# Splitting a weight piece into its high and low part with one instruction each, in the expert loop

**Profile.** The page is one execution under the profiler, slowest core; times in us unless marked ns, Lnnn a source line. Parts: engine busy times, 40 slices in busy tenths (PEclk is TensorE's granted clock), DMA queues, the critical chain, the costliest instruction groups (busy, mean ns, idle before and its releaser), DMA issues.

```text
span 1204.4 us, 18179 instructions
## 1 busy us (share of the span) xinstructions
PE 1172.6 (97%) x5908; PEld 979.5 (81%) x5908; DVE 994.2 (83%) x1255; ACT 811.4 (67%) x1100; POOL 21.1 (2%) x21
## 2 busy tenths in 40 slices
PE   7998999998999999999999999999999999999996
PEld 7977888887987888888888888888888888888884
DVE  6787545556687898998999899899899899889988
ACT  4774434443585776876876786787687687778765
POOL 0001000001000000000000000000000000000001
PEclk8998999999999999999999999999999999999998
DMA  9844555443523698999999999899899999899930
GB/s 366 355 151 156 218 177 207 177 177 118 210 82 137 254 367 337 350 357 339 360 354 343 364 355 358 330 353 350 343 343 366 353 350 358 346 347 351 357 127 35
DMA packets 48400, 342.69 MB, mean 285 GB/s; under 512 B 5664, under 2 KB 5792, under 8 KB 7152
## 3 DMA queue, kind: packets, MB, share of 16 engines
q1 hardware_dynamic: 47376, 336.70, 73.5%
q0 software_dynamic: 992, 5.56, 1.3%
HBM read 341.18 MB, written 1.05 MB: 284 GB/s over the span
## 4 chain that ended last, share of the span: by engine, by line
PE 89%; DVE 5%; ACT 4%; issue 1%; DMA 1%; DVEq 0%; SPq 0%; ACTq 0%
PE bank L424 18%; PE bank L426 18%; PE bank L425 18%; PE bank L576 9%; PE bank L582 9%; PE bank L579 9%; PE bank L651 3%; PE bank L597 2%; PE bank L418 1%; DMA x<-x_d 1%; ACT whi L765 1%; ACT scr L870 1%; PE bank L657 1%; PE bank L656 1%; DVE wlo L1010 1%
## 5 line engine op out<-in xcount | busy, mean ns | idle before, releaser
L1372 DVE TENSOR_TENSOR wlo<-raw,whi 128x1024 fp32r<-128x1024 f32 x528 | 615.9, 1218 | 40.5 <-ACT whi L971 40.2
L971 ACT ACTIVATE whi<-raw 128x1024 fp32r<-128x1024 f32 x528 | 520.6, 1052 | 0.0
L424 PE MATMUL bank<-whi,ah 128*128 128x512 f32 (+1 forms) x976 | 381.4, 391 | 3.4 <-DVE al L1022 2.5
L426 PE MATMUL bank<-whi,al 128*128 128x512 f32 (+1 forms) x976 | 371.8, 381 | 0.0
L425 PE MATMUL bank<-wlo,ah 128*128 128x512 f32 (+1 forms) x976 | 371.5, 381 | 0.0
L424 PEld LDWEIGHTS bank<-whi,ah 128*128 128x128 f32 x976 | 185.0, 190 | 35.9 <-DVE al L1022 3.4
L426 PEld LDWEIGHTS bank<-whi,al 128*128 128x128 f32 x976 | 184.5, 189 | 35.4
L425 PEld LDWEIGHTS bank<-wlo,ah 128*128 128x128 f32 x976 | 185.2, 190 | 31.5
L1010 DVE TENSOR_TENSOR wlo<-raw,whi 128x1024 fp32r<-128x1024 f32 x110 | 130.5, 1221 | 26.7 <-ACT whi L765 25.7
L765 ACT ACTIVATE whi<-raw 128x1024 fp32r<-128x1024 f32 x114 | 115.5, 1057 | 23.2 <-PE bank L426 17.2
L576 PE MATMUL bank<-whi,hth 128*128 128x512 f32 x400 | 125.0, 394 | 0.3
(11 more groups left out here) (232 smaller groups left out, 1037.6 us busy)
## 6 DMA issues: line engine op xcount, KB each, us to landing
raw<-W SPq DMA_DIRECT2D x318, 1024.0 KB, 5.2
scr<-gb_d POOLq DMA_DIRECT2D x3, 1024.0 KB, 5.1
x<-x_d SPq DMA_DIRECT2D x2, 512.0 KB, 6.1
raw<-W SPq DMA_DIRECT2D x2, 512.0 KB, 8.3
scr<-wbd_d POOLq DMA_DIRECT2D x2, 512.0 KB, 6.6
x<-gb_d POOLq DMA_DIRECT2D x1, 1024.0 KB, 5.1
out_d<-acc SPq DMA_DIRECT2D x4, 256.0 KB, 2.0
rtab<-rt_d POOLq DMA_DIRECT2D x1, 228.0 KB, 2.9
```

Source lines behind the costliest of these rows:

```text
L424: nc.tensor.matmul(out, sh, mh, start=first, stop=False, skip_group_check=True)
L426: return nc.tensor.matmul(out, sl, mh, start=False, stop=last, skip_group_check=True)
L971: nc.scalar.activation(whi[:, q % SPLIT, h * HW:(h + 1) * HW], raw[:, q % RING, h * HW:(h + 1) * HW], ACT.Copy).then_inc(hi_rdy, 1)
L1372: V.tensor_tensor(wlo[:, q % SPLIT, h * HW:(h + 1) * HW], raw[:, q % RING, h * HW:(h + 1) * HW], whi[:, q % SPLIT, h * HW:(h + 1) * HW].bi ...
```

**Timings so far.**

| | before |
|---|---|
| median of 3 runs | 1209.49 us (1206.54 to 1209.62) |
| span of the profiled execution | 1204.4 us |
| TensorE matmuls busy | 1172.6 us, 97% |
| VectorE busy | 994.2 us, 83% |
| ScalarE busy | 811.4 us, 67% |
| chain that ended last | TensorE 89%, VectorE 5%, ScalarE 4%, waiting for nothing seen 1%, DMA 1% |

**Reference program.**

```python
def layer(x, l):
    x = layer_norm(ALPHA * x + hybrid_mixer(x, ...), ln1_g[l], ln1_b[l])
    ffn = swiglu(x, ...) if l % 2 == 0 else moe_swiglu(x, ...)
    return layer_norm(ALPHA * x + ffn, ln2_g[l], ln2_b[l])

def moe_swiglu(x, ...):          # per block of an expert's tokens
    h = silu(xb @ wg[e]) * (xb @ wu[e])
    y = (h @ wd[e]) * w[:, None] # added to the rows of its tokens
```

**Change tried.** In the expert loop the high part of a piece is one ScalarE instruction over 2,048 columns, which waits until both halves of its slot are free and adds 2 to its semaphore; the low part is one VectorE instruction over 2,048 columns in the same way. Work that stood between the two halves moves: in step `T_MID`, `high_h` and `low_h` of the last chunk go ahead of the piece; in step 1, `silu` and `make_h` of chunk 0 go behind it. TensorE still waits by halves.

```diff
@@ ScalarE
                     act.wait_ge(raw_in[q % RING], j * (16 * FFP // RING) + 16 * (q // RING + 1))
-                    for h in range(2):
-                        act.wait_ge(used, j * (2 * FFP) + (2 * (q - SPLIT) + h + 1))
-                        nc.scalar.activation(whi[:, q % SPLIT, h * HW:(h + 1) * HW],
-                                             raw[:, q % RING, h * HW:(h + 1) * HW], ACT.Copy).then_inc(hi_rdy, 1)
-                        if i == T_MID and h == 0:
-                            high_h(NCH - 1)
-                        if i == 1 and h == 0:
-                            silu(0)
+                    if i == T_MID:
+                        high_h(NCH - 1)
+                    act.wait_ge(used, j * (2 * FFP) + (2 * (q - SPLIT) + 2))
+                    nc.scalar.activation(whi[:, q % SPLIT, :], raw[:, q % RING, :], ACT.Copy).then_inc(hi_rdy, 2)
+                    if i == 1:
+                        silu(0)
@@ VectorE
                     q = STREAM + i + 2
-                    for h in range(2):
-                        dve.wait_ge(hi_rdy, j * (2 * FFP) + (2 * q + h + 1))
-                        V.tensor_tensor(wlo[:, q % SPLIT, h * HW:(h + 1) * HW], raw[:, q % RING, h * HW:(h + 1) * HW],
-                                        whi[:, q % SPLIT, h * HW:(h + 1) * HW].bitcast(F32),
-                                        ALU.subtract).then_inc(lo_rdy, 1)
-                        if i == T_MID and h == 0:
-                            low_h(NCH - 1)
-                        if i == 1 and h == 0:
-                            make_h(0)
+                    if i == T_MID:
+                        low_h(NCH - 1)
+                    dve.wait_ge(hi_rdy, j * (2 * FFP) + (2 * q + 2))
+                    V.tensor_tensor(wlo[:, q % SPLIT, :], raw[:, q % RING, :], whi[:, q % SPLIT, :].bitcast(F32),
+                                    ALU.subtract).then_inc(lo_rdy, 2)
+                    if i == 1:
+                        make_h(0)
```

**Forecast.** The prediction took TensorE to bound the expert loop. Seven passages at 3.4 us gave 24 us, the loop's ends perhaps 1.5 us; 1209.5 + 25 made about 1234 us, range 1219 to 1243 us.

**Effect.** Slower: a run takes 2.3% more time than it did.

| | before | after |
|---|---|---|
| median | 1208.04 us (1206.54 to 1209.62, 4 runs) | 1236.36 us (1234.95 to 1236.53, 4 runs) |
| span of the profiled execution | 1204.4 us | 1234.7 us |
| TensorE matmuls busy | 1172.6 us, 97% | 1181.6 us, 96% |
| VectorE busy | 994.2 us, 83% | 984.5 us, 80% |
| ScalarE busy | 811.4 us, 67% | 797.2 us, 65% |

The ratio is 1.0233 (95% interval 1.0219 to 1.0247): the change made the kernel 28.3 us slower.

A forecast was written before the change was run, and what follows sets the result against it.

The forecast's parts named there:

- What the change saves: Expert loop: a little fixed time on VectorE and ScalarE, not the limit; whole pieces 2.3 and 1.95 us; wins almost nothing.
- The size at a passage: Where one expert passes to the next: first matmul from 793.89 to about 795.8, third piece 3.4 us late in all.
- The first term: Before an expert's last transposes: their product moves behind four low halves that start 0.9 us later; TensorE stalls 0.7 us.
- The step that was too favourable: Mid expert: about 5 us of work per piece fits within two pieces of lead, with 0.1 to 0.7 us to spare.
- The count: Whole loop: seven passages give 24 us, entry and end perhaps 1.5 us more; 1209.5 + 25 is about 1234 us.
- The ends: Entry and end of the expert loop: perhaps 1.5 us more in all.
- The way to the other side: Expert loop: VectorE and ScalarE rush ahead, absorbing late starts; time stays at 1209 us; within 0.3% given 0.09.

**Why the prediction was right.**

I had predicted 1234 us, slower with a chance of 0.88; the kernel takes 1236.36 us after 1208.04 us before, 28.3 us more.

- **Main cause.** Each piece of an expert's weights goes through ScalarE (high part) and then VectorE (low part) before TensorE can use it, and three slots give these two engines two pieces of lead. TensorE was full in the expert loop, so whatever makes it wait adds to the time. Inside an expert the lead is enough for whole pieces, but for one place. Where one expert passes to the next, the last transposes, high_h (ScalarE's copy of what was transposed), the first pieces' high and low parts, the gathered rows, a table load of 1.28 us and a copy of 1.01 us form one chain through ScalarE and VectorE. Joined instructions lengthen it, because a low part starts only when the whole high part is there and TensorE only when the whole low part is, and so does the small work that had to move out of the middle of a piece. With only the six steps around the passage put back to halves, and the small work to its old place, the kernel took 1211.47 us (ratio 1.0036 instead of 1.0233), while 27 of 33 steps stayed whole.
- **What the change saves.** I said a little overhead on engines that don't bound the kernel. Measured: a low part of 2,048 columns takes 2,291 ns, and two halves in a row took 2.35 us. VectorE's 12.4 us and ScalarE's 16.0 us less in the loop bought nothing, since TensorE was busy for 759.77 of 760 us. The Trainium skill, in "VectorE: DVE Perf Modes", section on the TRN2 errata, gives (N+151)/0.96 ns for a float32 addition of two tensors, 2,291 ns for 2,048 columns; the trace agrees, for the subtraction here.
- **The size at a passage.** I had estimated 3.4 us: 0.7 before the last transposes, 1.9 in all at the next expert's first matmul, 3.4 in all at the third piece. Measured: 0.87, then 0.87 + 1.04 = 1.91, then 1.91 + 1.10 = 3.01 us. The first term came out by another way than I said: not only do the low parts queue, the high part of the expert's last piece (D10) also waits until TensorE is through the whole of the piece that held its slot (A10; ScalarE idle 0.62 us there).
- **The step that was too favourable.** I let the middle of an expert fit with 0.1 to 0.7 us to spare. One place does not fit: before D4 (the down piece of chunk 4), where a sum and the gathering table stand ahead of the low part, TensorE loses 0.42 us per expert. With six steps halved this is nearly all that is left: an expert took 99.15 us there after 98.72. That my 3.4 us nearly equals the 3.45 us by which an expert grew is partly luck: I put 0.4 us too much at the change of experts, and I had counted nothing for the 0.42 us in the middle.
- **The count.** I took seven passages and 1.5 us for the ends, 25 us in all, on a median of 1209.5 us that became 1208.04 us with a fourth run. From the first expert's table load to the eighth's the profile grew by 24.5 us, and from the eighth's to the end it is 118.1 us instead of 114.4, 3.7 us more: 28.2 us. The ends were set too low: the eighth expert has stalls of its own, 2.4 us up to its last transposes. The two profiles differ by 2.0 us more, before the loop, in code that the change leaves alone.
- **The way to the other side** was that saved overhead lets VectorE and ScalarE run ahead. They can't: ScalarE waits for TensorE to free a slot (44.3 us in the loop) and VectorE for ScalarE (92.4 us).
- **What I underrated.** I put the move of silu and make_h of chunk 0 behind their piece at nothing, without a reason. With all pieces by halves and only the small work moved the kernel took 1219.66 us, 12.3 us more than before, and the largest wait there (0.76 us per expert) is the transposes of chunk 0 waiting for that make_h. In the change itself the third piece is so late that it hides this wait.
- **What stays open.** How much each engine's joined instruction costs by itself. With VectorE's side put back alone the kernel took 1237.34 us, but the mixed order made a wait of 2.49 us for low_h that the change doesn't have. With ScalarE's side put back alone it took 1235.25 us, so VectorE's side alone is enough for a loss of this size; there too a part comes through a wait (of chunk 0's transposes, 0.6 us per expert) that the change doesn't have.

**What to carry to other kernels.**

Handing a piece on by halves was worth more here than the overhead it costs, because the consumer is the full engine: the latency through two producers is then one half of each, not one whole of each. Check the fit at the tightest passage of the loop, not in its steady middle: putting back 6 of 33 steps took away 85% of the loss (1.97 of 2.33%). And when small work must move out of the middle of a piece, ask on each engine what it waits for: one engine that idled 2.13 us for a transpose, ahead of work that was ready, cost 11 of the 28 us (with only that copy moved behind the ready piece the kernel took 1225.42 us instead of 1236.36). The Trainium skill says in "Perfetto Trace Analysis", section "Optimizing Scalar/DVE Operations", that grouping can help if the engine is saturated, and "If Scalar/Vector aren't saturated, but are causing bubbles on other engines, breaking up instructions may allow work to be completed sooner"; the runs agree, with VectorE at 83% and ScalarE at 67% busy.

**What the runs showed of the hardware.**

Joining two instructions of 1,024 columns saved little here where they follow each other at once. In the kernel before, two halves in a row:

```profile
793.34 2.35 DVE L1372 TENSOR_TENSOR wlo<-raw,whi 128x1024 fp32r<-128x1024 f32 x2
...
803.00 2.00 ACT L971 ACTIVATE whi<-raw 128x1024 fp32r<-128x1024 f32 x2
```

On VectorE two halves in a row took 2.35 us against 2.29 us for the whole, on ScalarE 2.00 us against 1.91 us, though a single half is shown with 1.22 and 1.05 us: what a lone half shows beyond half of the pair overlaps with its neighbour. The granted clock stayed at 1.00, TensorE's upper level of 2.4 GHz, in the window from 420 to 1180 us, although TensorE idled there for 0.5 to 1.2 us three times per expert.
